# Moving one load, one addition and one final sum inside three engine queues of a hybrid encoder layer

## The edit

Three orders of instructions are changed; what is computed stays the same. In SyncE's queue `load_mix(n + 2)` is issued ahead of `load_o(n + 3)` for every tile, no longer only for the first. In GpSimd's queue the last `add_half` is made ahead of the two `embedding_low`... subtractions' first one, where it stood behind the sum remainders of the first pair. In VectorE's queue, at the end, `half_gain(3)` comes ahead of `half_e(4)`, and the two last sums of tile 0 are taken apart: the right half ahead of `half_gain(4)`, the left half behind `last_mean(1)`.

```diff
             for n in range(NT):
+                if n + 2 < NT:
+                    load_mix(n + 2)
                 if n == 0:
-                    load_mix(n + 2)
                     sp.wait_ge(o_st[1], 16 * 4)
                 if n + 3 < NT:
                     load_o(n + 3)
-                if 1 <= n < NT - 2:
-                    load_mix(n + 2)
                 if 1 <= n < NT - 1:
                     load_x_again(n + 1)
...
             o_scale(0)
             add_half(0)
             o_scale(1)
-            for k in range(1, len(HALF) - 1):
+            for k in range(1, len(HALF)):
+                if k == len(HALF) - 1:
+                    embedding_low(0)
                 add_half(k)
-            embedding_low(0)
             embedding_low(1)
...
             sums_low(0)
-            add_half(len(HALF) - 1)
             gp.wait_ge(fin["x_sum"], len(HALF))
...
             last_mean(0, 2, 3)
+            half_gain(3, 0, LEFT)
             half_e(4, 1, LEFT, 4)
-            half_gain(3, 0, LEFT)
+            dve.wait_ge(fin["t_done"], 2 * LAST + 3)
+            last_sum(0, (RIGHT,))
             half_gain(4, 1, LEFT)
             last_mean(1, 1, 4)
+            last_sum(0, (LEFT,))
             dve.wait_ge(fin["t_done"], 2 * LAST + 4)
-            last_sum(0, (RIGHT, LEFT))
             last_sum(1, (RIGHT, LEFT))
```

## What the kernel has to compute

```python
def rms_norm(x, g):
    return x * lax.rsqrt(jnp.mean(x * x, axis=-1, keepdims=True) + EPS) * g
...
o = rms_norm(o, sub_norm) * (1.0 - lam_init)          # per head of 64
mix = jnp.concatenate([o_att * jax.nn.silu(g_att), o_lru * jax.nn.silu(g_lru)], axis=-1)
h = h + jnp.einsum('bsc,cd->bsd', mix, w_out[l])
e = jnp.einsum('bsp,pd->bsd', p[l], w_ple[l]) * jax.nn.sigmoid(
    jnp.einsum('bsd,de->bse', h, w_pg[l]))
h = h + rms_norm(e, g_ple[l])
```

## Baseline

| what | value |
|---|---|
| time, median of three runs | 1034.01 us (1032.86 to 1034.5) |
| profiled execution, its own time | 1032.86 us |
| its span | 1031.1 us |
| TensorE matmul | 991.2 us busy, 96% |
| VectorE | 671.5 us busy, 65% |
| ScalarE | 638.0 us busy, 62% |
| GpSimd | 483.5 us busy, 47% |
| DMA | 154.55 MB, mean 150 GB/s |
| mean granted TensorE clock | 0.991 |

### Profiler output for the unedited kernel

One profiled execution on the slowest core, in us unless ns is written; L12 is line 12 of the kernel. 1 busy time (PEld: TensorE's weight loads), 2 busy tenths in 40 slices (PEclk: granted clock), 3 DMA queues, 4 the chain that ended last, 5 costly groups with the idle time before them and its releaser, 6 DMA issues.

```text
span 1031.1 us, 15665 instructions
## 1 busy us (share of the span) xinstructions
PE 991.2 (96%) x5720; PEld 786.0 (76%) x5720; DVE 671.5 (65%) x1118; ACT 638.0 (62%) x1050; POOL 483.5 (47%) x396
## 2 busy tenths in 40 slices
PE   8999999999999999989999999999988997999996
PEld 7867777777788888878777777777766886888875
DVE  4645857592583341579999999999857562444444
ACT  7748485846632232579999999999746442444442
POOL 1163343626666540155676677666610135554451
PEclk9999999999999999999999999999999998999998
DMA  9651543323256437669866657623557680122222
GB/s 346 260 151 36 174 148 103 118 82 133 75 178 185 134 102 207 199 167 241 210 174 172 176 160 180 155 64 139 176 175 235 206 274 10 41 92 81 84 72 82
DMA packets 106908, 154.55 MB, mean 150 GB/s; under 512 B 10312, under 2 KB 69192, under 8 KB 106824
## 3 DMA queue, kind: packets, MB, share of 16 engines
q1 hardware_dynamic: 106688, 153.55, 49.7%
q10 hardware_dynamic: 144, 0.00, 0.0%
HBM read 104.17 MB, written 46.20 MB: 146 GB/s over the span
## 4 chain that ended last, share of the span: by engine, by line
PE 70%; DVE 15%; issue 8%; ACT 3%; DMA 2%; POOL 2%; SPq 0%; DVEq 0%; ACTq 0%; POOLq 0%
DVE E_ L1905 10%; PE b_ps L2350 6%; PE b_ps L2352 6%; PE b_ps L2351 6%; PE b_ps L2212 6%; PE b_ps L2214 5%; PE b_ps L2213 5%; PE o_ps L2407 3%; PE s_ps L2363 3%; PE w_ps L2324 3%; PE uT_ps L2287 2%; PE left_ps L2537 2%; PE left_ps L2540 2%; PE left_ps L2539 2%; DVE ratio L1914 2%
## 5 line engine op out<-in xcount | busy, mean ns | idle before, releaser
L1387 ACT ACTIVATE E_<-E_,nmax 128x1024 f32<-128x1024 f32 (+1 forms) x184 | 186.5, 1018 | 13.2 <-DVE nmax L1905 13.2
L1905 DVE CUSTOM_DVE_ANT_0 E_<-s_ps,bias 128x1024 f32<-128x1024 f32 (+1 forms) x184 | 188.2, 1057 | 9.8 <-PE s_ps L2363 9.6
L1089 POOL TENSOR_TENSOR E_<-E_,ratio 128x576 f32<-128x576 f32 (+3 forms) x92 | 84.5, 919 | 92.8 <-DVE E_ L1921 92.8
L1092 POOL TENSOR_TENSOR E_<-E_ 128x576 f32<-128x576 f32 (+3 forms) x92 | 103.6, 1126 | 7.2
L2214 PE MATMUL b_ps<-u_hi,wA_lo 128*128 128x512 f32 x256 | 99.8, 390 | 0.0
L2363 PE MATMUL s_ps<-KL,QL 128*128 128x512 f32 x256 | 88.6, 430 | 8.1 <-DVE nmax L1905 8.0
L1402 ACT ACTIVATE WT<-w_ps 128x1024 f32<-128x1024 f32 (+1 forms) x96 | 83.5, 870 | 5.9 <-PE w_ps L2324 5.5
L2212 PE MATMUL b_ps<-u_hi,wA_hi 128*128 128x512 f32 x216 | 85.5, 396 | 0.0
L2324 PE MATMUL w_ps<-ident,E_ 128*128 128x128 f32 x624 | 83.5, 273 | 2.1 <-ACT WT L1402 2.0
L2324 PEld LDWEIGHTS w_ps<-ident,E_ 128*128 128x128 f32 x624 | 72.5, 140 | 15.2 <-issue 6.3
L2213 PE MATMUL b_ps<-u_lo,wA_hi 128*128 128x512 f32 x216 | 84.1, 389 | 0.0
(11 more groups left out here) (345 smaller groups left out, 2590.7 us busy)
## 6 DMA issues: line engine op xcount, KB each, us to landing
QL<-qk_t SPq DMA_DIRECT2D x32, 256.0 KB, 7.3
KL<-qk_t SPq DMA_DIRECT2D x32, 256.0 KB, 8.5
bias<-line_d SPq DMA_DIRECT2D x8, 960.0 KB, 11.8
x_sb<-in_x SPq DMA_DIRECT2D x12, 512.0 KB, 9.2
z_ch<-z_stage SPq DMA_DIRECT2D x24, 256.0 KB, 3.3
qk_t<-qh SPq DMA_DIRECT2D x24, 256.0 KB, 2.3
qk_t<-ql SPq DMA_DIRECT2D x24, 256.0 KB, 2.8
mf<-mix_t SPq DMA_DIRECT2D x24, 256.0 KB, 5.2
```

The lines of the kernel that those rows point to most:

```text
L1092: gp.tensor_tensor(one, one, two, ALU.add).then_inc(w_gp, 1)
L1387: act.activation(e, e, ACT.Exp, bias=nmax[:, n % 5, c:c + 1], scale=-1.0, accum_out=sums[:, n % 5, c:c + 1]).then_inc(e_done, 1)
L1905: dve.tensor_tensor_reduce(weights_at(n)[:, c, 0:n_tok], s_ps[:, c, 0:n_tok], b[:, ::-1], -1.0, 3e38, ALU.add, ALU.min, nmax[:, n % 5, c:c ...
```

## Timing with the edit

Change in run time: +0.78%.

The kernel got slower: 1040.63 us (median of 7 runs, 1036.82 to 1042.84) against 1032.86 us (median of 7, 1031.17 to 1034.5). The ratio is 1.0078, 95% interval 1.0059 to 1.0097. The profiled execution took 1040.31 us, its span is 1038.5 us, and TensorE was busy for 995.4 us of it at a mean granted clock of 0.988.

The account below looks back on a forecast made before the run. The prediction took TensorE to have little slack in the mixing stage, waiting on ScalarE's scaling behind late loads. It summed 1034.0 + 10 - 6.7 - 0.2 to about 1037.5 us, range 1031.5 to 1042.

Parts of the forecast that it names:

- The reorder costs plus 10 us: Mixing stage: gate-tile load ahead of attention-tile load adds 10 us, 8 from stalls and 2 from slower transfers and matmuls.
- The first slip: Mixing stage, first late attention tile: ScalarE's scaling ends near 776 and the transpose slips by about 3.4 us.
- Three or four stalls: Mixing stage: the wait returns once per tile, uncovered by products of about 6 us; three or four stalls cost 8 us.
- 8 us in all, and 2 us more for slower transfers and the lower clock: Mixing stage: 8 us of stalls, plus 2 us for transfers slower than 2.6 us and lower-clock matmuls after stalls.
- The early addition gives 6.7 us: Gate stage: the 5.53 us stall and 2 us of slow matmuls go, 0.75 us comes back: minus 6.7 us.
- The stall of 5.53 us: Gate stage: TensorE stands still 5.53 us before the third gate product; the early half addition was to remove this.
- GpSimd's longer way to the sum remainders: Gate stage: one embedding subtraction (2.4 us) ahead of the sum remainders moves the second gate product by 0.75 us.
- The final sums give 0.2 us: Kernel's end: one VectorE sum moves into the wait for ScalarE's last square, last half product 0.35 us later: minus 0.2.
- The strongest way to the other side: Mixing stage: transfers land quickly, only two tiles stall, reorder costs 4 us, time 1031 us; chance of faster 0.18.

## Looking back

### Why the prediction was right in its direction and short in one term

**The main cause.** The kernel got slower by 7.8 us because moving the gate-tile load ahead of the attention-tile load made each attention tile land later, behind an event it had not waited for before. With this one move the kernel took 1047.3 us against 1031.2 us: +16.1 us. The other two moves together, a GpSimd addition made earlier and the final sums put in another order, gave 7.2 us back (1024.0 us against 1031.2 us).

**Slower, about 1037.5 us, range 1031.5 to 1042.** The direction was right, and 1040.6 us lies in the range. The cause that was named is the one that the runs show. But the step forecast from 1034.0 us was 3.5 us and the measured one, from 1032.9 us, is 7.8 us, over twice as much, and the range reached below the time of before. The terms as stated (+10, -6.7, -0.2) also add up to 1037.1 and not 1037.5 us.

**The reorder costs plus 10 us.** The mechanism was right, the size was short: the traces show 16.3 us. The gate buffer is single, so its load must wait until VectorE has made the gate product of the tile before, and what is issued behind it waits too. Before, the square of the attention tile came 0.88 us after that event on average, at times ahead of it; after, 4.16 us. The loop is closed: gate product, load, square, copy, root, scaling, transpose, next gate product; its first turn with a late load took 9.4 us (from the end of one gate product to the end of the next, 767.3 to 776.7 us). A product of 6 us doesn't cover it. The first slip was forecast at 3.4 us, and counted from the start of the stage the transpose came 3.35 us later. Three or four stalls were forecast, and there were four new ones (3.7, 0.7, 2.2 and 3.5 us), beside the two of before.

**The step that failed: "8 us in all, and 2 us more for slower transfers and the lower clock".** TensorE waited 10.1 us longer in the mixing stage, where 8 were forecast, and its slower matmuls took another 6.2 us, where 2 were set aside for them and the transfers together.

- *The transfer behind the gate tile.* I took 2.6 us from issue to landing, from one tile. That tile was the shortest of eight in the kernel before: they took 2.6 to 6.8 us from issue to square, 4.6 us on average. With the gate tile's 256 KB directly ahead, the square came 4.2 us after the event on average, where it came 3.0 us after it when the attention tile was issued just as late but ahead of the gate tile. This is small for one tile, but it lies in the loop and recurs: with the attention tile still first in the queue and only held back until the same event, the kernel took 1038.5 us, +7.3 us, and with the gate tile put ahead of it 1047.3 us, another 8.7 us. I had expected the late issue to be nearly everything.
- *The clock.* This is the larger miss. The 485 matmuls of the stage kept TensorE busy for 102.0 us before and 108.2 us after, at a mean granted clock of 0.97 and 0.92. The price can be seen by itself in two products with half tiles, which have time to hide a late load, did hide it and still took 13.1 and 13.2 us for 11.5 us, 3.3 us together: they follow stalls of 2.16 and 3.54 us, and the granted clock over them was 0.88 and 0.87. The size of this term differs between traces: with the load reorder alone TensorE waited as long (17.7 us in all), and was busy for 105.8 us. The rows show the two levels: matmuls of 512 columns start 0.43 us apart behind such a stall and 0.23 us apart once the granted clock is 1.00 again, 1.2 and 2.4 GHz. The Trainium skill, "TensorE: Matmul & The Clock Gate", Part 1, says that the default state is the throttled one and activity releases it, with 426.7 and 215.7 ns from start to start for 512 columns; the traces agree at the lower level and are slightly above it at the higher.

**What makes a late load expensive is the head of ScalarE's queue.** The prediction said that ScalarE squares the late tile before it copies the mixed one and scales the next. That was right: with the reorder kept and only the square moved behind the scaling, the kernel took 1034.5 us and not 1047.3 us, although the loads came just as late.

**The early addition gives 6.7 us.** Right: the gate stage became 7.3 us shorter with the whole change and 6.5 us shorter with the loads in their old order. The stall of 5.53 us and the slow matmuls behind it went. GpSimd's longer way to the sum remainders was forecast to cost 0.75 us; the second gate product waits 0.91 us where it waited 0.19 us, so it cost 0.72. The forecast laid this on an embedding subtraction, but both subtractions stood ahead of the remainders before as well; what is new ahead of them is the addition itself, 2.4 us.

**The final sums give 0.2 us.** Wrong, though it decides nothing: from the start of TensorE's last matmul to the end of VectorE's last sum it was 5.73 us before, 5.96 us with the whole change and 5.98 us with the loads in their old order. The first half sum did go into the wait for ScalarE's last square, but the last half product of `e` started 0.26 us later against the last joined sum (3.61 us after it, not 3.35), and the last mean, the root and the last two sums hang on it.

**The strongest way to the other side** was that transfers would land quickly without row loads ahead, only two tiles would stall, and the time would be 1031 us. Six transposes waited, where two did before, so four were new. The late load took 3.7 us from issue to square on average with the gate tile ahead of it.

### What to carry to other kernels

Before moving a load ahead of another in one queue, write down the event each of them waits for: a load into a single buffer passes its wait on to all that is issued behind it. Then look at what stands first in the queue that consumes it; work that doesn't need the late data should stand ahead of the instruction that does. In a loop that is already tight, price a load by its landing with its new neighbour ahead of it, and count the slow matmuls after each stall as a term of their own.

### What the runs showed that was not expected

One issue and 256 KB ahead delayed a landing by about 1.2 us on average over eight tiles, and this made 8.7 us of time, more than the late issue itself (7.3 us). In the mixing stage of the two traces it is 7.7 us: 4.8 us more of waiting for `O_n`, and 2.9 us more of busy time for the same 485 matmuls (102.95 and 105.84 us).

Stalls of nearly the same length had different effects on the clock. In the kernel with the reorder alone a stall of 2.08 us stood ahead of the same product for which it was 2.16 us in the kernel after, and the product took 11.6 us at a granted clock of 1.00:

```profile
814.90:826.50 11.60, 11.60 (x53) 9.46 (x54) 7.35 (x8) 5.09 (x12) 0.00 (x0) 1.00 0.57 171
```

The kernel with a quarter of the gate tile ahead has a stall of 2.15 us at the same place, and its product took 11.6 us as well. So of three stalls within 0.1 us of each other one was followed by 1.6 us of slow matmuls and two by none.

This goes with the spread of the times. Of the seven executions of the kernel after, the fastest (1036.82 us) had a mean granted clock of 0.992 and the slowest (1042.84 us) one of 0.987; 0.005 of 1040 us would be about 5 us (my estimate), and the two are 6.0 us apart. With a quarter of the gate tile ahead it was 0.991 at 1041.44 us and 0.986 at 1047.0 us. Which comes first, longer waits or the lower clock, these means do not say.
